# A gated delta rule block: decay sums with the 0/1 matrix as TensorE's weights and the split gates moving

### Which function is being tuned?

```python
g = -exp(a_log) * softplus(a_in + dt_bias)               # (1, 1024, 4 heads), float32
g = cumsum(g, within a chunk)
diff = g[..., :, None] - g[..., None, :]                 # (tokens i, j of a chunk)
decay = where(causal, exp(where(causal, diff, 0)), 0)
a_low = where(strict, (k_beta @ k.T) * decay, 0)         # then triangular solves with a_low + I,
...                                                      # and a scan over the chunks
```

### What was edited?

The roles in the decay sums are exchanged. `gt` is now the stationary operand of the matmul, in float32r. GpSimd splits all log gates once into a high and a low part, and for each chunk multiplies `le` by both parts of all four heads, in one instruction of 128x1024 (before: 128x512). TensorE streams each part as 512 columns, and adds both in PSUM. `gt` is built in the place of a mask and copied over, and `kk_diag` has one buffer instead of two, which makes room.

```diff
-    kk_diag = [r.take(f"kk_diag{b}", [P, GDN_HEADS, P]) for b in range(2)]
-    gtg = [r.take(f"gtg{b}", [P, GDN_HEADS, P]) for b in range(2)]
+    kk_diag = r.take("kk_diag", [P, GDN_HEADS, P])
+    leg = [r.take("leg0", [P, 2, GDN_HEADS, P], f32r),
+           Region(R2 + 60 * 1024).take("leg1", [P, 2, GDN_HEADS, P], f32r)]
...
-            pool.affine_select(out=gt[:, :], in_=gt[:, :], compare_op=ALU.is_gt, fill=0.0,
-                               base=0, pattern=[[-1, P]], channel_multiplier=1)
+            link(pool.affine_select(out=gt_at, in_=gt_at, compare_op=ALU.is_gt, fill=0.0,
+                                    base=0, pattern=[[-1, P]], channel_multiplier=1))
+            pool.tensor_copy(gt[:, :], gt_at)
...
+            link(pool.tensor_copy(g_parts[:, :, 0, :], g_log[:, :, :]))
+            link(pool.tensor_tensor(g_parts[:, :, 1, :], g_log[:, :, :], g_parts[:, :, 0, :].bitcast(f32), ALU.subtract))
             for pair in PREP_AT.values():
                 for c in pair:
                     if c >= 2:
                         pool.wait_ge(decay_summed, c - 1)
-                    pool.tensor_tensor(gtg[c % 2][:, :, :], heads_of(gt), per_head(g_log[:, c, :]), ALU.mult).then_inc(gtg_ready, 1)
+                    pool.tensor_tensor(leg[c % 2][:, :, :, :].rearrange("p a h n -> p (a h) n"),
+                                       le[:, :].unsqueeze(1).broadcast_to([P, 2 * GDN_HEADS, P]),
+                                       g_parts[:, c, :, :].bitcast(f32).rearrange("p a h -> p (a h)").unsqueeze(2).broadcast_to(
+                                           [P, 2 * GDN_HEADS, P]), ALU.mult).then_inc(gtg_ready, 1)
...
-                    for h in range(GDN_HEADS):
-                        last = pe.matmul(ps[:, 4 + b, h * P:(h + 1) * P], gtg[b][:, h, :], le[:, :], start=True, stop=True)
+                    for part in range(2):
+                        last = pe.matmul(ps[:, 4 + b, :], gt[:, :], leg[b][:, part, :, :].rearrange("p h n -> p (h n)"),
+                                         start=(part == 0), stop=(part == 1))
                     last.then_inc(decay_summed, 1)
```

More of the change, by code:

```diff
@@ L101, in hybrid_block @@
     le = c.take("le", [P, P])
-    gt = c.take("gt", [P, P])
+    gt = c.take("gt", [P, P], f32r)
     ones = c.take("ones", [P, P])
@@ L114, in hybrid_block @@
     tok_sc = [c.take(f"tok_sc{b}", [P, 64]) for b in range(2)]
+    g_parts = c.take("g_parts", [P, TT, 2, GDN_HEADS], f32r)
     k_inv = c.take("k_inv", [P, TT, GDN_HEADS])
@@ L933, in _ @@
             link = Chain(pool, pool_chain)
+            gt_at = masks[:, 0, :]
             pool.memset(ones[:, :], 1.0)
@@ L940, in _ @@
             link(pool.memset(le[:, :], 1.0))
-            link(pool.memset(gt[:, :], 1.0))
+            link(pool.memset(gt_at, 1.0))
             pool.affine_select(out=ident[:, :], in_=ident[:, :], compare_op=ALU.not_equal, fill=1.0,
@@ L1662, in key_means @@
                     dve.wait_ge(key_len, c - 1)
-                link(dve.tensor_tensor(kk_diag[b][:, :, :], heads_view(ps[:, 6 + b, :]), heads_of(ident), ALU.mult))
-                link(dve.tensor_reduce(k_ss[b][:, 0, :], kk_diag[b][:, :, :], axis=AX.X, op=ALU.add))
+                link(dve.tensor_tensor(kk_diag[:, :, :], heads_view(ps[:, 6 + b, :]), heads_of(ident), ALU.mult))
+                link(dve.tensor_reduce(k_ss[b][:, 0, :], kk_diag[:, :, :], axis=AX.X, op=ALU.add))
                 dve.tensor_scalar(k_ss[b][:, 0, :], k_ss[b][:, 0, :], EPS, None, ALU.add).then_inc(key_ss, 1)
@@ L2045, in _ @@
                     pe.wait_ge(mid_dve.sem, mid_dve.after("g"))
-                    for j, tri in enumerate((le, gt, ones)):
-                        last = pe.matmul(ps[:, 6, j * 32:(j + 1) * 32], tri[:, :],
+                    for j, tri in enumerate((le[:, :], gt[:, :].bitcast(f32), ones[:, :])):
+                        last = pe.matmul(ps[:, 6, j * 32:(j + 1) * 32], tri,
                                          g_log[:, :, :].rearrange("p t h -> p (t h)"), start=True, stop=True)
```

### What does the profiler show before the change?

How to read it: one execution, slowest core, us unless ns; L and a number is a source line. 1 busy time by engine, 2 the same in 40 slices (tenths; PEclk the granted TensorE clock), 3 DMA queues, 4 the chain that set the end, 5 groups by cost and what they waited for, 6 DMA issues and landing times.

```text
span 1271.9 us, 17471 instructions
## 1 busy us (share of the span) xinstructions
PE 1229.7 (97%) x6204; PEld 1025.3 (81%) x6204; DVE 826.0 (65%) x1260; ACT 470.4 (37%) x776; POOL 410.0 (32%) x371
## 2 busy tenths in 40 slices
PE   6999999999889999899999999999999999999999
PEld 5788777887778888888878888888888887888877
DVE  5446787885566766634575666565565579677776
ACT  5131332432243443324453333333333344344342
POOL 5001111243112221201664656565575456100000
PEclk9998999999899999999999999999999999999999
DMA  7311234455722321032414665653667349684545
GB/s 231 116 51 33 79 98 136 133 164 158 233 86 60 103 57 54 1 114 102 132 35 157 207 207 174 216 192 123 198 227 268 109 139 311 185 258 145 171 124 174
DMA packets 190886, 183.17 MB, mean 144 GB/s; under 512 B 19598, under 2 KB 146908, under 8 KB 190812
## 3 DMA queue, kind: packets, MB, share of 16 engines
q1 hardware_dynamic: 190688, 182.16, 45.4%
q10 hardware_dynamic: 124, 0.04, 0.0%
HBM read 124.50 MB, written 56.62 MB: 142 GB/s over the span
## 4 chain that ended last, share of the span: by engine, by line
PE 69%; DVE 16%; issue 5%; POOL 3%; ACT 3%; DMA 2%; SPq 0%; ACTq 0%; DVEq 0%; POOLq 0%
PE ps L2367 30%; PE ps L2372 13%; PE ps L2138 5%; PE ps L2278 5%; PE ps L2015 5%; DVE stage L1607 2%; PE ps L2245 2%; PE ps L1993 2%; PE ps L2214 2%; PE ps L2233 1%; DVE w_lo L1488 1%; DVE row_stat L1818 1%; DVE stage L1601 1%; POOL mla_sc L980 1%; DVE xop L1870 1%
## 5 line engine op out<-in xcount | busy, mean ns | idle before, releaser
L2367 PE MATMUL ps<-xop,wop_hi 128*128 128x512 f32 x1232 | 380.3, 390 | 1.7 <-ACT snap L1435 0.8
L2367 PEld LDWEIGHTS ps<-xop,wop_hi 128*128 128x128 f32 x1232 | 230.9, 188 | 51.1 <-issue 2.3
L2367 PE MATMUL ps<-xop,wop_lo 128*128 128x512 f32 x616 | 239.9, 389 | 0.0
L2372 PE MATMUL ps<-dop,wop_hi 128*128 128x512 f32 x440 | 136.3, 391 | 2.7 <-DVE x L1968 2.7
L2367 PEld LDWEIGHTS ps<-xop,wop_lo 128*128 128x128 f32 x616 | 115.7, 188 | 24.0
L1886 DVE TENSOR_TENSOR wop_lo<-w_sumS,wop_hi 128x512 fp32r<-128x512 f32 (+1 forms) x104 | 87.8, 846 | 68.7 <-ACT wop_hi L1368 68.7
L1886 DVE TENSOR_TENSOR wop_lo<-w_pair,wop_hi 128x512 fp32r<-128x512 f32 (+1 forms) x76 | 84.9, 1118 | 35.6 <-ACT wop_hi L1368 35.6
L2015 PE MATMUL ps<-act_hi,w_hi 128*128 128x512 f32 x320 | 104.3, 407 | 0.2 <-DVE stage L1607 0.2
L1968 DVE TENSOR_TENSOR x<-x,ps 128x512 f32<-128x512 f32 x112 | 76.7, 684 | 37.7 <-PE ps L2372 37.7
L2372 PEld LDWEIGHTS ps<-dop,wop_hi 128*128 128x128 f32 x440 | 81.9, 188 | 22.5 <-DVE wop_lo L1886 3.9
L2015 PE MATMUL ps<-act_lo,w_hi 128*128 128x512 f32 x320 | 99.6, 393 | 0.0
(11 more groups left out here) (314 smaller groups left out, 2306.6 us busy)
## 6 DMA issues: line engine op xcount, KB each, us to landing
w_pair<-in_w_gate_up SPq DMA_DIRECT2D x44, 512.0 KB, 5.3
hidden<-up SPq DMA_DIRECT2D x22, 512.0 KB, 3.0
wd_rows<-in_w_down SPq DMA_DIRECT2D x22, 512.0 KB, 5.4
raw<-in_w_in SPq DMA_DIRECT2D x21, 512.0 KB, 4.4
wd_raw<-down_sums SPq DMA_DIRECT2D x12, 768.0 KB, 8.1
down_sums<-wd_rows SPq DMA_DIRECT2D x33, 256.0 KB, 2.6
wd_raw<-in_w_down SPq DMA_DIRECT2D x9, 768.0 KB, 7.8
qkv_kept<-qkv_st SPq DMA_DIRECT2D x12, 512.0 KB, 5.3
```

The source lines that it names most:

```text
L2367: last = pe.matmul(ps[:, bank, :].rearrange("p (t n) -> p t n", n=P), w[:, k, :], a[:, k, :, :], start=(p in ("P1", "P2", "P7") and k == 0 ...
L2372: last = pe.matmul(ps[:, bank, :], w[:, k, :], a[:, k, :], start=(p in ("P1", "P2", "P7") and k == 0 and w is wop_hi[s] and a is hi), stop ...
```

### How long did it take before?

| what | value |
| --- | --- |
| median of 3 runs | 1272.95 us (1271.55 to 1273.26) |
| span of the profiled execution | 1271.9 us |
| TensorE matmul busy | 1229.7 us (97%) |
| VectorE busy | 826.0 us (65%) |
| ScalarE busy | 470.4 us (37%) |
| GpSimd busy | 410.0 us (32%) |
| granted TensorE clock, mean | 0.993 |

### Did it help?

Change in run time: +0.76%.

The changed kernel took 1281.62 us (median of 4 runs, 1281.06 to 1283.7); the kernel before took 1272.65 us beside it. The ratio is 1.0076, with a 95% interval of 1.0062 to 1.0089: slower by about 9 us. The profiled execution is the longest of the four (1283.7 us, span 1281.9 us). On the page, TensorE's records fall from 6204 to 6156, and VectorE is busy 833.6 us instead of 826.0.

What follows compares the result with a forecast made beforehand. VectorE's chain, held up by GpSimd's doubled products, was taken to bound the kernel: 6.1 us from pairs two to four plus 1 to 1.5 us from the first, so 1272.95 + 7 = 1280 us, range 1273.5 to 1284.5 us.

Steps and rivals of the forecast that it cites:

- VectorE's chain sets the start of the rounds, and TensorE's gain reaches nothing: In the decay sums, VectorE's chain, not TensorE, releases the rounds; none of TensorE's 3 to 4 us reaches the end.
- GpSimd's product and a VectorE operation with both inputs in SBUF exclude each other: Beside GpSimd's products, such VectorE operations end late; a chunk's product doubles from 1.02 to about 2.04 us.
- Two products' growth per pair, 2 x 1.02 us, three times: 6.1 us: Pairs two to four of the chunks delay VectorE's chain by 2.04 us each, 6.1 us together.
- The first pair, 1 to 1.5 us in the rotary work: The first pair's products fall on the rotary work before VectorE's chain and cost another 1 to 1.5 us.
- GpSimd's splits of the gates: The two small splits of the log gates on GpSimd were said to be off the path, with no cost counted.
- Nothing else on the path: Beyond the chunk pairs' delays, no loss was counted; gate splits and the mask's copy were called off the path.
- The rival named in the forecast: VectorE doesn't wait for a whole product, which overlaps it; TensorE's 3 to 4 us reach the end: 1269.5 us; faster 0.08.

### Why the prediction came out right, and where it was incomplete

The forecast was 1280 us, slower by 7 us; measured were 1281.62 us, slower by 9.0 us. The main cause is the one forecast: GpSimd multiplies 1,024 elements per chunk in one instruction instead of 512, and VectorE, whose chain releases the rounds of the delta rule, waits for that instruction to end. It costs 6.1 us: 5.1 in the last three pairs of chunks and 1.0 in the first. A second cause was not seen: with fewer TensorE instructions, a read of instructions falls on the last stores of the keys, and the solve behind them starts 1.2 us later. What is left of the 9.0 us is not explained. The forecast took the products 1 us too dear and left the other losses out; that it came within 1.6 us is in part luck.

**VectorE's chain sets the start of the rounds, and TensorE's gain reaches nothing.** Right. The forecast was 3 to 4 us less on TensorE, with none of it at the end. The sums shrank from 7.8 to 5.5 us and the kernel still got slower. With GpSimd multiplying one part alone and TensorE streaming that part twice, the kernel took 1274.84 us, and not the 1268 to 1270 that a gain of TensorE would have given. After the change, TensorE waits 4.8 us in front of the key products for VectorE's `pA` (the scaled key products), which it did not before.

**GpSimd's product and a VectorE operation with both inputs in SBUF exclude each other.** Right, and by the instruction: the same product written as two instructions of 128x512 brought `w_lo` (the low part of the next weights, made on VectorE) back from 2.91 to 2.06 us, and the kernel to 1275.75 us, though GpSimd multiplied just as much. The Trainium skill, SBUF — State Buffer, Who interferes with whom, says that a VectorE instruction with two SBUF inputs contends with a GpSimd instruction that reads SBUF, because its second input comes through a read interface that both share, and calls this contention an exclusive lock. The trace agrees: with two inputs in SBUF, `w_lo` went from 2.06 to 2.91 us, and an operation with one input in PSUM kept its 0.68.

**Two products' growth per pair, 2 x 1.02 us, three times: 6.1 us.** The mechanism held, and the size was a little too large. A product of 1,024 elements takes 1.90 us, not twice 1.02, so it grew by 0.88. The second `pA` scaling grew from 0.81 to 1.67 us and `w_lo` from 2.06 to 2.91: 1.7 us per pair, 5.1 us in all.

**The first pair, 1 to 1.5 us in the rotary work.** Right at the low end, 1.03 us, but as a difference of two larger terms. Operations of 0.28 and 0.42 us there took 1.26 and 2.00. On the other side, GpSimd's splits of the gates, called off the path in the forecast, start the first product 0.6 us later behind the `w_lo` near 214 us (7.60 us, against 7.00). Two scalings of 128x4, which took 0.92 and 1.08 us beside a product before, now come ahead of it and take 0.23 and 0.27. Writing the product in two did not remove the loss: from the `w_lo` near 214 us to that near 230 us it took 16.34 us, against 15.45 before. Its timeline shows why: four short rotary operations in a row each end 0.1 to 0.3 us behind one of the four products. With half the product, the same span is 14.76 us.

**Nothing else on the path.** This step failed. The new passes are 32 loads and matmuls instead of 128, and the page has 48 records fewer in the matmul row and as many fewer loads. One block of instructions is therefore read at another time: at about 301 us, in the middle of the last pair's stores, and no longer between 286 and 288 us, when none is issued. The issue of four stores then takes 3.15 us instead of 1.91, and the solve, which needs these blocks, starts 1.2 us later. Eight passes of 128 columns, the same sums with the old number of instructions, set it right: from the last `w_lo` to the first step of the solve 10.71 us against 11.98, and 1279.04 us in all. Making the two passes twice, so that TensorE is busy longer, changed nothing (1281.87 us). The Trainium skill, Runtime: NRT & Kernel Launch, Instruction fetch mechanics, says that each engine reads its own instructions in blocks of 16 KiB over a queue of its own, and calls the cost mostly hidden. The trace shows packets of 16 KB on such a queue; here one of them cost the queue that issues stores 1.2 us. That the block is TensorE's is inferred, since the trace names only the queue: measured from the last `w_lo`, the read starts 7.7 to 7.8 us ahead with 128 loads and matmuls, 0.7 and 0.4 us ahead with 64, and 1.3 to 3.8 us behind with 32.

**What stays open.** What is shown adds up to 7.3 us of the 9.0. In the trace, another 1.3 us lie in the first round, where TensorE's second stay at the lower clock (1.2 GHz) is longer: from 349.4 to 356.2 us, against 343.7 to 347.1 before. The two go together in all eight traces: from the end of the solve to VectorE's first `E` (a product with the decays in the first round) it takes 33.05 to 33.46 us in the three with a stay as long as the changed kernel's, and 31.97 to 32.56 us in the five with one as short as before. All three long ones have fewer TensorE instructions, but two kernels with as few have a short one, so no run ties the stay to the change. Executions of one kernel differ in their mean granted clock, too: with eight passes of 128 columns, four executions at 0.992 or 0.993 took 1277.73 to 1279.37 us, and two at 0.989 took 1281.84 and 1283.4. The traced execution of the changed kernel had 0.989. So the 1.3 us may belong to that execution; but its other three, at 0.991 to 0.993, took 1281.06 to 1281.71 us, and what they lose beyond the 7.3 us has no trace.

The rival named in the forecast, an overlap of the doubled product with VectorE that would let TensorE's gain through to 1269.5 us, is excluded by the timeline: `w_lo` did its own 1.1 us only when the product had ended.

### What carries over to other kernels?

Work that moves from TensorE to GpSimd can be paid by VectorE, if VectorE runs operations with both inputs in SBUF beside it: find them in the timeline and count, for each, the wait until the GpSimd instruction beside it ends. If GpSimd has to do more, give it two short instructions rather than one long one, so that VectorE gets its turn between them (here 5.9 of 9 us came back). A row of short operations gains nothing by it, since it meets each instruction in turn (here the first pair's 1 us stayed). A change of an engine's instruction count can move a block read onto somebody else's critical issue, so compare the times of such reads before blaming the instructions that were changed.

### What did the runs show of the hardware that was not expected?

- In all eight traces, each unusually long issue of a store of the prepared keys between 255 and 312 us (ten issues of 1.1 to 1.8 us; all others take 0.33 to 0.47) overlaps a 16 KB packet on the queue of instructions, and ends 0.38 to 0.40 us behind the packet's end. Where the packet falls into a pause of the store queue, nothing is lost.
- Whether TensorE was busy 5.5 or 10.0 us with the sums made no difference to the kernel (1281.62 and 1281.87 us), and neither did 5.3 or 8.9 us with the product in two instructions (1275.75 and 1275.78 us).
- A VectorE operation of 128x256 that takes 0.42 us alone took 2.00 us beside a GpSimd product of 1.95 us, and ended 0.27 us behind it: the wait was set by the other engine's instruction, and not by the operation's own size.
